# Compressed branch of a sparse-attention layer: exponential one head later, sums two heads behind, first queries turned in the setup, second mask in the stream, no unread product

## What was changed

- ScalarE takes the exponential of a head one step later, behind the query part of the head after next; the loop's other ScalarE work keeps its place.
- GpSimd adds up and gates two heads behind instead of one, ahead of its subtraction.
- The first head's queries are turned in the setup, behind the keys and ahead of the compressed keys' second product; their high and low parts are written there too. Three fills with zeros move to earlier places.
- The second group's mask is turned inside the first step of the selected and window stream, into two other banks, and moved out there.
- The products that nothing reads are gone (3 ahead of the loop and 1 in each of 16 steps).

```diff
@@ -855,15 +855,17 @@
                     pool.wait_ge(c_mm, 2)
                     nc.gpsimd.memset(CKS[:].bitcast(F32), 0.0).then_inc(zeroed, 1)
                     nc.gpsimd.memset(CK2[:].bitcast(F32), 0.0).then_inc(zeroed, 1)
+                    pool.wait_ge(zeroed, 3)
+                    nc.gpsimd.memset(QLM2[DK:P].bitcast(F32), 0.0).then_inc(k_zero, 1)
                 pool.wait_ge(k_hi, n + 1)
                 nc.gpsimd.tensor_copy(stack[0:DK, g, cols], hi[0:DK, g, cols].bitcast(F32)).then_inc(k_cp, 1)
+            pool.wait_ge(k_lo, 8)
+            pool.wait_ge(k_cp, 8)
+            nc.gpsimd.memset(KW2[DK:DK + NSEL].bitcast(F32), 0.0).then_inc(k_zero, 1)
             pool.wait_ge(k_hi, 9)
             nc.gpsimd.tensor_copy(CKS[0:DK, :, 0:NCMP], CK2[0:DK, :, 0:NCMP].bitcast(F32)).then_inc(k_cp, 1)
-            pool.wait_ge(k_lo, 9)
             pool.wait_ge(t_st, 2)
             pool.wait_ge(k_cp, 9)
-            nc.gpsimd.memset(KW2[DK:DK + NSEL].bitcast(F32), 0.0).then_inc(k_zero, 1)
-            nc.gpsimd.memset(QLM2[DK:P].bitcast(F32), 0.0).then_inc(k_zero, 1)
             pool.wait_ge(k_zero, 2)
 
             def below_max(hd):
@@ -890,14 +892,14 @@
                                         ).then_inc(e_gated, 1)
 
             pool.wait_ge(c_sm, 8)
-            for n in range(NH + 1):
+            for n in range(NH + 2):
                 if n + 2 < NH:
                     stage_q(n + 2)
+                if n >= 2:
+                    add_up(n - 2)
+                    gate_p(n - 2)
                 if n < NH and max_on_pool(n):
                     below_max(n)
-                if n:
-                    add_up(n - 1)
-                    gate_p(n - 1)
             for U in range(N_ALL):
                 hd, br, i, k0, nb = unit(U)
                 p, c = PX[U % 7][:, 0:nb * P], U % 8
@@ -1341,6 +1343,17 @@
                                start=True, stop=True)
                 m.then_inc(k_tr, 1)
 
+            def turn_q(hd):
+
+                pe.wait_ge(t_st, hd + 1)
+                if hd:
+                    pe.wait_ge(t_hi, hd)
+                    pe.wait_ge(t_lo, hd)
+                for t in range(NT):
+                    m = nc.tensor.transpose(ps[:, t // 4, t % 4 * P:t % 4 * P + P], STQ[:, hd % 2, t].rearrange("p a d -> p (a d)"),
+                                            ident)
+                m.then_inc(t_tr, 1)
+
             pe.wait_ge(z_evac, Z1_UNITS + ZE)
             compress(0)
             for n in range(4):
@@ -1348,6 +1361,8 @@
             compress(1)
             for n in range(4, 8):
                 turn_k(n)
+            pe.wait_ge(c_gelu, 2)
+            turn_q(0)
             pe.wait_ge(c_gelu, 4)
             pe.wait_ge(w_in, 80)
             for u in range(4):
@@ -1373,17 +1388,6 @@
             pe.wait_ge(k_lo, 8)
             pe.wait_ge(c_sm, 8)
 
-            def turn_q(hd):
-
-                pe.wait_ge(t_st, hd + 1)
-                if hd:
-                    pe.wait_ge(t_hi, hd)
-                    pe.wait_ge(t_lo, hd)
-                for t in range(NT):
-                    m = nc.tensor.transpose(ps[:, t // 4, t % 4 * P:t % 4 * P + P], STQ[:, hd % 2, t].rearrange("p a d -> p (a d)"),
-                                            ident)
-                m.then_inc(t_tr, 1)
-
             def cmp_scores(hd):
 
                 pe.wait_ge(t_hi, hd + 1)
@@ -1449,9 +1453,12 @@
             def imp_mask(g):
 
                 pe.wait_ge(i_dve, (g + 1) * (4 + 2 * NT))
-                pe.wait_ge(e_tpev, 12 if g == 0 else NH)
+                if g == 0:
+                    pe.wait_ge(e_tpev, 12)
+                else:
+                    pe.wait_ge(e_o, NH)
                 for t in range(NT):
-                    m = nc.tensor.transpose(ps[0:NSEL, 4 + t // 4, t % 4 * P:t % 4 * P + P], REP[:, t, :], ident)
+                    m = nc.tensor.transpose(ps[0:NSEL, 4 + 2 * g + t // 4, t % 4 * P:t % 4 * P + P], REP[:, t, :], ident)
                 m.then_inc(i_mtr, 1)
 
             def scores(U):
@@ -1462,7 +1469,7 @@
                     pe.wait_ge(a_in[hd // 2 % 2], 128 * (hd // 4 + 1))
                 if U == 0:
                     pe.wait_ge(ki_in, 32)
-                    pe.wait_ge(k_zero, 1)
+                    pe.wait_ge(k_zero, 2)
                 if U >= 2:
                     pe.wait_ge(x_max, U - 1)
                 stack, second = ((KSS, KS2), (KWS, KW2))[br]
@@ -1473,18 +1480,9 @@
                     m = mm(o, low_mask(hd)[:, i * P:(i + 1) * P], second[:, g, k0 * P + c:k0 * P + c + w], start=False, stop=True)
                 m.then_inc(x_qk, 1)
 
-            def unread(count):
-
-                for _ in range(count):
-                    mm(ps[DK:P, 5, :], ident[:, 0:DK], cs[:, 0:HALF], start=True, stop=True)
-
-            unread(3)
-            turn_q(0)
             for n in range(NH + 4):
                 if n == 0:
                     cmp_scores(n)
-                if n < NH:
-                    unread(1)
                 if n + 1 < NH:
                     turn_q(n + 1)
                 if 0 < n < NH:
@@ -1507,8 +1505,6 @@
                     if n < NH + 3:
                         scores(2 * (n - NH) - 2)
                         scores(2 * (n - NH) - 1)
-                    else:
-                        imp_mask(1)
 
             def turn_p(U):
 
@@ -1530,8 +1526,8 @@
                 hd, br, i, k0, nb = unit(2 * s)
                 if s >= N_S and s % N_S == FIRST[i // 4]:
                     pe.wait_ge(x_ev, s // N_S * 2 - i // 4)
-                elif s in FIRST:
-                    pe.wait_ge(e_o, NH)
+                elif s == 0:
+                    pe.wait_ge(i_mtrev, 2)
                 for kb in range(nb):
                     for e in range(2):
                         m = mm(ps[DK * e:DK * (e + 1), 6 + i // 4, i % 4 * P:i % 4 * P + P],
@@ -1539,13 +1535,15 @@
                                start=kb == 0 and s % N_S == FIRST[i // 4], stop=kb == nb - 1 and s % N_S == LAST[i // 4])
                 m.then_inc(x_pv, 1)
 
-            pe.wait_ge(i_mtrev, 2)
+            pe.wait_ge(e_tpev, NH)
             for s in range(N_STEP + 1):
                 for U in (2 * s + 4, 2 * s + 5):
                     if U < N_ALL:
                         scores(U)
                 if s < N_STEP:
                     turn_p(2 * s)
+                if s == 0:
+                    imp_mask(1)
                 if s:
                     weigh_p(s - 1)
                 if s < N_STEP:
@@ -1902,6 +1900,15 @@
                 act.wait_ge(k_tr, n + 1)
                 A((KS2, KW2)[j][:, g, half * HALF:(half + 1) * HALF], ps[:, 4 + n % 4, :], ACT.Copy,
                   scale=gains[:, 2 + j:3 + j]).then_inc(k_hi, 1)
+            def q_high(hd):
+
+                act.wait_ge(t_tr, hd + 1)
+                if hd >= 2:
+                    act.wait_ge(e_qk, hd - 1)
+                    act.wait_ge(t_sv[hd % 2], 32 * (hd // 2))
+                A(QHH[:, hd % 2, :].rearrange("p (t n) -> p t n", t=NT), turned_q(P), ACT.Copy, scale=q_gain8).then_inc(t_hi, 1)
+
+            q_high(0)
             act.wait_ge(c_sm, 4)
             A(cmx[0:NCMP, 4:6], cmx[0:NCMP, 2:4], ACT.Sqrt).then_inc(c_sd, 1)
             act.wait_ge(k_tr, 9)
@@ -1909,14 +1916,6 @@
             A(CK2[:, :, 0:NCMP], ps[:, 6, 0:P].rearrange("p (g n) -> p g n", g=NG)[:, :, 0:NCMP], ACT.Copy,
               scale=gains[:, 1:2]).then_inc(k_hi, 1)
 
-            def q_high(hd):
-
-                act.wait_ge(t_tr, hd + 1)
-                if hd >= 2:
-                    act.wait_ge(e_qk, hd - 1)
-                    act.wait_ge(t_sv[hd % 2], 32 * (hd // 2))
-                A(QHH[:, hd % 2, :].rearrange("p (t n) -> p t n", t=NT), turned_q(P), ACT.Copy, scale=q_gain8).then_inc(t_hi, 1)
-
             def cmp_turned(hd):
 
                 act.wait_ge(e_tp, hd + 1)
@@ -1941,7 +1940,7 @@
             def mask_turned(g):
 
                 act.wait_ge(i_mtr, g + 1)
-                A(MT16[g][:], bank(4, 2)[0:NSEL, :], ACT.Copy).then_inc(i_mtrev, 1)
+                A(MT16[g][:], bank(4 + 2 * g, 2)[0:NSEL, :], ACT.Copy).then_inc(i_mtrev, 1)
 
             def expo(U):
 
@@ -1951,20 +1950,23 @@
                 A(p, p, ACT.Exp, bias=nmx[:, U % 16:U % 16 + 1], scale=-1.0, accum_out=sums[:, U % 32:U % 32 + 1]
                   ).then_inc(x_exp, 1)
 
-            q_high(0)
+            def cmp_exp(hd):
+
+                p = PC[hd % 5]
+                if max_on_pool(hd):
+                    act.wait_ge(e_sub, (hd + 1) // 2)
+                    A(p[:], p[:], ACT.Exp, scale=-1.0).then_inc(e_exp, 1)
+                else:
+                    act.wait_ge(e_max, hd + 1)
+                    for t in range(NT):
+                        m = A(p[:, t], p[:, t], ACT.Exp, bias=cmax(hd)[:, t:t + 1], scale=-1.0)
+                    m.then_inc(e_exp, 1)
+
             for n in range(NH + 4):
                 if n + 1 < NH:
                     q_high(n + 1)
-                if n < NH:
```

(40 more changed lines are left out.)

## The program it belongs to

```python
ck = rms_norm(compress(kc, pos_k, w1_k, w2_k), k_norm[0])
cv = compress(vc, pos_v, w1_v, w2_v)
...
s = jnp.einsum('bqghd,bngd->bghqn', qi, ck).astype(jnp.float32) * scale
s = s + tab[t5_bucket(qpos[:, None] - cend[None, :])].transpose(2, 3, 0, 1)
s = jnp.where(valid_c, s, NEG_INF)
p_c = jax.nn.softmax(s, axis=-1) * jnp.any(valid_c, axis=-1)[:, None]
o_c = jnp.einsum('bghqn,bngd->bqghd', p_c.astype(cv.dtype), cv)
imp = jnp.einsum('bghqn,nm->bgqm', p_c, ov)
...
_, idx = lax.top_k(score, n_top)
```

## Baseline

| | us |
|---|---|
| median of 3 runs | 2818.74 |
| lowest, highest | 2816.94, 2823.42 |
| profiled execution's own time | 2813.47 |
| its span | 2811.0 |
| TensorE matmuls busy | 2709.2 (96%) |
| VectorE busy | 1375.0 (49%) |
| GpSimd busy | 1028.6 (37%) |
| ScalarE busy | 819.0 (29%) |

### One profiled run, no edit

How to read it: one execution, slowest core, us unless ns; L and a number is a source line. 1 busy time by engine, 2 the same in 40 slices (tenths; PEclk the granted TensorE clock), 3 DMA queues, 4 the chain that set the end, 5 groups by cost and what they waited for, 6 DMA issues and landing times. The chain is left out here.

```text
span 2811.0 us, 37799 instructions
## 1 busy us (share of the span) xinstructions
PE 2709.2 (96%) x14838; PEld 2184.1 (78%) x14838; DVE 1375.0 (49%) x2230; ACT 819.0 (29%) x1659; POOL 1028.6 (37%) x591
## 2 busy tenths in 40 slices
PE   8999989999999999999988899999999999999999
PEld 5777667788888888888766688888778888888887
DVE  6645644724432444363146666666555433444333
ACT  4526552211110111123134566666412111101110
POOL 5343573313321333231135444445532312333121
PEclk9999999999999999999988999999999999999999
DMA  4110001101111111120333413221210110111102
GB/s 157 45 45 16 1 31 61 60 31 60 60 45 37 38 60 60 45 105 35 120 73 68 120 50 99 50 50 50 91 60 30 60 45 15 60 60 60 45 15 90
DMA packets 32931, 161.77 MB, mean 58 GB/s; under 512 B 6679, under 2 KB 7063, under 8 KB 19687
## 3 DMA queue, kind: packets, MB, share of 16 engines
q1 hardware_dynamic: 29256, 141.92, 15.8%
q10 hardware_dynamic: 3552, 18.18, 1.6%
HBM read 140.87 MB, written 17.23 MB: 56 GB/s over the span
## 5 line engine op out<-in xcount | busy, mean ns | idle before, releaser
L952 PE MATMUL ps<-U_hi,W_hi 128*128 128x512 f32 (+2 forms) x1552 | 613.5, 395 | 32.6 <-DVE U_lo L2160 11.5
L730 POOL CAST W_hi<-W_raw 128x2048 fp32r<-128x2048 f32 x89 | 175.8, 1975 | 1198.0 <-DMA W_raw<-in_pieces 1153.8
L956 PE MATMUL ps<-U_lo,W_hi 128*128 128x512 f32 (+2 forms) x1552 | 608.2, 392 | 0.0
L957 PE MATMUL ps<-U_hi,W_lo 128*128 128x512 f32 (+2 forms) x1552 | 607.9, 392 | 0.0
L736 POOL TENSOR_TENSOR W_lo<-W_raw,W_hi 128x2048 fp32r<-128x2048 f32 x89 | 424.1, 4766 | 6.8
L519 DVE CAST hid_hi<-sqr 128x512 fp32r<-128x512 f32 x128 | 229.6, 1793 | 386.0 <-ACT sqr L500 385.7
L496 ACT ACTIVATE relu<-ps 128x512 f32<-128x512 f32 x128 | 76.5, 597 | 1119.0 <-PE ps L957 1119.0
L952 PE MATMUL ps<-hid_hi,W_hi 128*128 128x512 f32 x1024 | 398.5, 389 | 0.0
L956 PE MATMUL ps<-hid_lo,W_hi 128*128 128x512 f32 x1024 | 398.4, 389 | 0.0
L957 PE MATMUL ps<-hid_hi,W_lo 128*128 128x512 f32 x1024 | 398.3, 389 | 0.0
L528 DVE TENSOR_TENSOR H<-H,ps 128x512 f32<-128x512 f32 x256 | 175.9, 687 | 417.0 <-PE ps L957 416.3
(11 more groups left out here) (310 smaller groups left out, 3593.7 us busy)
## 6 DMA issues: line engine op xcount, KB each, us to landing
W_raw<-in_pieces SPq DMA_DIRECT2D x90, 1024.0 KB, 4.9
RSB<-es_d SPq DMA_DIRECT2D x16, 512.0 KB, 6.1
QHH<-qh_d SPq DMA_DIRECT2D x32, 256.0 KB, 4.9
RWB<-ew_d SPq DMA_DIRECT2D x16, 320.0 KB, 7.1
H<-in_xT ACTq DMA_DIRECT2D x2, 2048.0 KB, 7.3
h_d<-H ACTq DMA_DIRECT2D x1, 4096.0 KB, 12.8
W1C<-in_w1c SPq DMA_DIRECT2D x4, 1024.0 KB, 6.0
qh_d<-QHH SPq DMA_DIRECT2D x16, 256.0 KB, 2.8
```

The source lines that it names most:

```text
L730: nc.gpsimd.tensor_copy(W_hi[:, k, :], W_raw[:, k, :]).then_inc(split_hi, 1)
L952: m = mm(o, a_hi, b_hi, start=first, stop=False)
L956: mm(o, a_hi, b_lo, start=False, stop=False)
L957: return mm(o, a_lo, b_hi, start=False, stop=last)
```

## A guess before measuring

With no engine full, a ring from head to head was taken to set the compressed branch's pace. Start 5.4, ring 11 and end 1.5 us sum to 18 us, giving 2801 us, between 2789 and 2814; faster with 0.84.

## On the chip

The kernel now needs 1.1% less time.

The kernel after the change takes 2786.55 us (median of 4 runs, 2785.54 to 2793.6), against 2819.1 us before in the same comparison: ratio 0.9888, 95% interval 0.9868 to 0.9908, so 32.5 us by the medians. Before's profiled execution was shorter than its median.

A forecast was written before the change was run, and what follows sets the result against it.

The forecast's parts named there:

- a ring from head to head: Compressed branch: query parts, bias and maximum, exponential, next query part set the pace; at most 22.4 us leaves it.
- the subtraction's 1.04 us: Compressed branch, odd heads: GpSimd's subtraction ahead of the exponential stands on the ring, 1.04 us each, counted 8 times.
- I count half: Loop over the heads: of at most 22.4 us leaving the ring, 11 us counted as gained.
- 22.4 us of exponentials and subtractions on the ring: Loop over the heads: at most 8 x 1.76 + 8 x 1.04 us leaves the ring with the exponential a head later.
- the next limits: Compressed branch: TensorE, with 141.7 us of work left, and VectorE's own sequence limit the ring's gain to 11 us.
- The start, 5.4 us predicted: Ahead of the heads: unread products (4.46 us) and 1.90 us before the second head's turn leave the path; net about 5.4.
- a delay of the compressed keys of 1 us: Setup: moving the first turn and its high part there delays the compressed keys by about 1 us, an estimate.
- The end, 1.5 us predicted: Start of the stream: no more wait for the second mask's move, 0.90 us, with its turn about 1.5 us.
- The first mask's way through memory: Stream's first scores: this way could hold a few microseconds back.
- the way to a slower kernel: Compressed branch: without unread products the clock could fall from about 0.84 to 0.55; slower given 0.06.
- the feared case: Whole stretch at clock 0.55: TensorE's 141.7 us take some 216, lengthening the 200 us by 16, to about 2835 us.

## Afterwards

### Why the prediction had the direction and not the size

**The main cause.** The time fell because the exponential was moved one head later on ScalarE. Alone, in the kernel before, this move brought 2818.14 us to 2794.93 us, 23.2 us, and cut the loop over the heads (from the start of the first head's bias to that of the last) from 115.5 to 94.2 us. Taken out of the changed kernel, it cost 23.2 us (2786.55 to 2809.71), of which 15.6 lie in the loop and 7.3 in the tail behind it (up to the first product with values in the selected and window stream); that the two totals agree is chance. The rest of the change added 8.4 us to what the move alone brings (2794.93 to 2786.55): in the traces 5.7 us of it lie in the start, 1.9 in the tail and none in the loop.

**The mechanism was right.** The prediction said that a ring from head to head (query part, bias and maximum, exponential, next query part) set the pace, with no engine full. Before, ScalarE stood idle for 55.5 us in front of the exponentials, and VectorE for 41.8 us in front of the query parts that ScalarE wrote behind them; after, for 0.0 and 11.2 us. Beside this ring ran a path of nearly the same length that the prediction didn't name. In this stretch of the kernel before's chain of waits, it goes from the fourth head's normalization to the seventh head's bias through four operations of GpSimd: the head's sum, its gate, the staging of a later head's queries for TensorE, and the subtraction of the maximum (start, us, what):

```profile
1482.02 0.69 DVE PC L2595
1482.78 1.27 POOL PACC L883
1484.11 1.04 POOL PC L889
1485.15 1.72 POOL STQ L840
1486.98 1.04 POOL PC L873
...
1488.57 1.00 ACT PTC L1925
1489.58 0.96 ACT ZQ L1932 x2
1490.53 1.01 ACT QHH L1918
...
1492.77 0.68 DVE PC L2577
```

Sum, gate, staging and subtraction take 1.27 + 1.04 + 1.72 + 1.04 = 5.07 us there. The prediction had counted the subtraction's 1.04 us alone. Three of the eight subtractions began so, right behind the staging, in this stretch 0.17 us after VectorE's maximum was ready; the other five waited 22.3 us in all for VectorE's maximum, which is the ring as it was predicted. An exponential that is due a step later lets ScalarE write the query part without waiting for that subtraction, and so for whatever the subtraction waits for.

**The step that failed: "I count half".** Of the 22.4 us of exponentials and subtractions on the ring, the prediction counted 11 us as gained, because TensorE and VectorE would be the next limits. The loop gained 20.9 us with the whole change and 21.3 with the move alone. The half came from no row. The 22.4 us were also no upper bound: they took seven of the eight instructions of an even head's exponential (1.76 us; all eight took 2.01) and left out an odd head's exponential behind its subtraction (0.62 us); with these the operations named come to 29.3 us. The engines named as the next limits look right, but they came in after some 21 us, not after 11: with the move alone TensorE was busy for 83.9 of 94.2 us, and with the whole change VectorE for 85.9 of 94.6. In the loop before, VectorE had 75.0 us of work in 115.5 us, so 40.5 us of idle time stood ahead of that limit. TensorE's 95.0 us of busy time could have been such a limit only at the clock of 0.82 that it had there: with the move alone it ran the same 550 instructions in 83.9 us, at a clock of 0.95. With 21 instead of 11 us for the ring, the sum would have been 28 us, where the traces show 30.0 for the three parts.

**The start, 5.4 us predicted, gained 7.2.** The first head's bias came 36.9 us after the setup's first product (with the compression weights, up to which the program is unchanged) instead of 44.1. With the unread products (those that nothing reads) removed alone it came 38.8 us after it, so they were worth 5.3 us, and turning the first queries in the setup some 1.9 us more (one profiled execution of each kernel). For that move the prediction had counted a delay of the compressed keys of 1 us and no gain. The delay fits: the setup's last copy, of the gates, started 26.9 us after the setup's first product instead of 26.1, 0.8 us later.

**The end, 1.5 us predicted:** the tail behind the loop fell from 27.6 to 25.7 us, 1.9 us. Of the 1.5 us only the 0.90 of the mask's move came from a row. The first mask's way through memory, which the prediction feared for the stream's first scores, held nothing back that shows: in the chain of waits after the change these scores start at 1554.40 us, where TensorE's work ahead of them ends.

**The clock, named as the way to a slower kernel, did fall, and cost little.** Its granted mean in the loop was 0.82 before and 0.79 after. The prediction feared a stretch of 200 us at 0.55 throughout and took 0.84 as its mean before; the profile gives 0.87, and by its working the feared case would have come to some 2843 us instead of 2835. The unread products do hold the clock up: with the later exponential it was 0.95 and 0.94 with them, and 0.78 and 0.79 without; with the exponential in its old step 0.82 with them, and 0.72 and 0.75 without. The two levels, 1.2 and 2.4 GHz, show in the score products of the kernel before: the first head's follow each other by 0.21 us, the second head's by 0.11 us. With one unread product put back in each step of the changed kernel, the loop took 91.6 us instead of 94.6, but the first bias came 2.3 us later, the tail took 29.7 us instead of 25.7, and the kernel took 2790.96 us, with runs that overlap those of the changed kernel (2786.55). Removing the products is thus a wash: done alone in the kernel before, it made no difference (ratio 1.0001, interval 0.9991 to 1.0010). The 5.3 us gained at the start and 3.4 in the loop were lost again, 4.1 us in the tail at a clock of 0.84 instead of 1.00 and 4.2 us behind it.

**What the sums two heads behind do.** GpSimd's sums and gates two heads behind are no part of the move's gain, since the move alone brought the loop to 94.2 us with GpSimd's old order. But with the unread products gone, the old order made the kernel 9.4 us slower (2795.91 us, loop 99.9 us): sum, gate and staging then stand in a row, 4.2 us, between a head's last step on VectorE and the turn of a later head's queries. So the kernel without unread products needs the new order to reach 94.6 us; with an unread product in every step the two orders lie 2.6 us apart (94.2 and 91.6). The new order has a price on VectorE: its 16 multiplications of a head's weights, which meet GpSimd's staging, took 21.0 us with it, also with the exponential back in its own step, but 11.7 us with the exponential moved and the old order kept.

**What stays open.** The tail took 25.7 to 27.6 us at a clock of 1.00 and 29.7 to 33.0 us at clocks of 0.71 to 0.84, in four kernels; why the clock falls there in one kernel and not in another stays open. So does why the setup, behind an unchanged program, started 1.65 us later in the profiled execution of the changed kernel. The span fell by 27.1 us and the medians differ by 32.5; the runs of the kernel before spread over 13 us (2811.99 to 2824.8), and the profiled execution lay near their lower end.

### What to carry to other kernels

Where several engines work in fixed orders on one loop, look for the operation in front of which an engine idles while independent work for the next turn stands behind it in the same stream; deferring that operation by one turn takes it, and the wait for its producer, out of that work's way. Here the loop gained 21.3 us, with 21.1 us of exponentials on ScalarE and 55.5 us of waits in front of them. The next engine's idle time in that very stretch bounds the gain, as long as its own work stays the same (40.5 us of VectorE's here, of which about half was gained); a factor put on it for caution needs a row of its own. Then look for two engines that now run at once and had not before: two groups of VectorE's instructions grew by 10.1 and 3.4 us, the larger growth with GpSimd's new order and not with the exponential's move.

### What had not been expected of the hardware

VectorE's multiplication of a head's weights (128 x 504, both inputs in SBUF, from which GpSimd reads too) took 2.35 to 2.36 us instead of 0.68 when it started just behind GpSimd's staging of 1.92 us, in 6 of 16 heads; a 128 x 8 product on VectorE took up to 0.99 instead of 0.17 us. VectorE is thereby near 9.7 of 10 us in most windows of the changed loop (length; TensorE, weight load, VectorE third, ScalarE, GpSimd; clock; DMA share; GB/s), and nearest to being the new limit:

```profile
1500.00:1510.00 10.00, 10.00 (x83) 8.41 (x82) 9.69 (x15) 7.26 (x15) 6.19 (x5) 1.00 0.48 105
1510.00:1520.00 10.00, 8.77 (x70) 7.01 (x68) 9.66 (x17) 7.08 (x15) 7.05 (x7) 1.00 0.49 107
1520.00:1530.00 10.00, 7.23 (x59) 6.27 (x59) 9.76 (x12) 5.64 (x13) 7.05 (x5) 0.99 0.24 52
```

Products that nothing reads raised the granted clock in the changed kernel's loop from 0.79 to 0.94 and still gave the kernel nothing that its runs could show.
